# Gates of a channel mixer kept in blocks of 36 tokens and fetched for four groups of units at a time

**Profile.** How to read it: one execution, slowest core, us unless ns; L and a number is a source line. 1 busy time by engine, 2 the same in 40 slices (tenths; PEclk the granted TensorE clock), 3 DMA queues, 4 the chain that set the end, 5 groups by cost and what they waited for, 6 DMA issues and landing times. The chain is left out here.

```text
span 4201.7 us, 49863 instructions
## 1 busy us (share of the span) xinstructions
PE 3705.8 (88%) x17208; PEld 2789.5 (66%) x17208; DVE 2486.1 (59%) x5436; ACT 991.9 (24%) x2782; POOL 1505.6 (36%) x1332
## 2 busy tenths in 40 slices
PE   9798967777999989989999689958999899899996
PEld 4477854445877767767777445536777677677775
DVE  0155542332698888865555523355988988745556
ACT  0133202221222255520000122211212455300000
POOL 0021113331054566655545100000335665655542
PEclk9899878887999989989999899979999899899998
DMA  3100058885498999999999574414788999999996
GB/s 134 44 14 19 26 144 236 225 243 167 168 356 296 363 401 416 416 404 364 400 398 394 209 252 164 158 41 162 286 318 343 402 416 417 396 380 380 395 405 233
DMA packets 366291, 1154.18 MB, mean 275 GB/s; under 512 B 33602, under 2 KB 157139, under 8 KB 338074
## 3 DMA queue, kind: packets, MB, share of 16 engines
q0 software_dynamic: 159920, 570.80, 35.7%
q1 hardware_dynamic: 180330, 511.00, 33.3%
q10 hardware_dynamic: 25792, 69.21, 4.4%
HBM read 1084.85 MB, written 61.52 MB: 273 GB/s over the span
## 5 line engine op out<-in xcount | busy, mean ns | idle before, releaser
L2095 POOL DMA_INDIRECT peer_ru<-in_u_rows,peer_expert x512 | 768.4, 1501 | 1639.9 <-DVE peer_dot L2411 803.1
L2178 PE MATMUL peer_bank<-peer_xT,peer_u 128*128 128x288 f32 x4096 | 1034.7, 410 | 0.0
L2178 PEld LDWEIGHTS peer_bank<-peer_xT,peer_u 128*128 128x128 f32 x4096 | 777.7, 193 | 206.8 <-issue 0.8
L2411 DVE CUSTOM_DVE_ANT_0 peer_ru<-peer_ru,x 128x1024 f32<-128x1024 f32 x512 | 626.0, 1223 | 466.2 <-PE peer_bank L2233 424.4
L2401 DVE SCALAR_TENSOR_TENSOR y<-peer_rv,peer_weight,y 128x1024 f32<-128x1024 f32 x512 | 658.5, 1286 | 87.5 <-issue 52.8
L2103 POOL DMA_INDIRECT peer_rv<-in_v_rows,peer_expert x512 | 526.1, 1028 | 231.3 <-issue 145.7
L2233 PE MATMUL peer_bank<-peer_u 128*128 128x288 f32 x1408 | 354.0, 413 | 27.6 <-DMA peer_u<-in_v 27.6
L2255 ACT ACTIVATE peer_act_g<-peer_dot 128x1 f32<-128x1 f32 x512 | 103.3, 202 | 1146.0 <-DVE peer_dot L2411 1139.4
L2233 PE MATMUL peer_bank<-region 128*128 128x288 f32 x1408 | 345.0, 406 | 0.0
L2233 PEld LDWEIGHTS peer_bank<-peer_u 128*128 128x128 f32 x1408 | 271.3, 194 | 108.6 <-DMA peer_u<-in_v 33.3
L2233 PEld LDWEIGHTS peer_bank<-region 128*128 128x128 f32 x1408 | 267.5, 190 | 73.9
(11 more groups left out here) (528 smaller groups left out, 4759.8 us busy)
## 6 DMA issues: line engine op xcount, KB each, us to landing
peer_u<-in_uT SPq DMA_DIRECT2D x128, 1024.0 KB, 8.6
peer_u<-in_v SPq DMA_DIRECT2D x32, 2048.0 KB, 13.1
region<-in_v SPq DMA_DIRECT2D x32, 2048.0 KB, 12.2
mlstm_w_in<-in_w_in_o SPq DMA_DIRECT2D x30, 1792.0 KB, 7.3
mla_vals<-in_cache_ckv POOLq DMA_DIRECT2D x256, 128.0 KB, 4.5
peer_held<-in_wq SPq DMA_DIRECT2D x16, 2048.0 KB, 8.9
mla_keys<-in_keysT SPq DMA_DIRECT2D x176, 144.0 KB, 4.7
scratch_early<-peer_hidden ACTq DMA_DIRECT2D x44, 576.0 KB, 9.8
```

What stands on the lines that cost most here:

```text
L2095: pool.indirect_dma_start(ru[:, n % U_ROWS, :], None, u_rows, bass.IndirectOffsetOnAxis(ap=expert[:, T, k:k + 1], axis=0)).then_inc(ru_in[ ...
L2178: mm = mmul(bank[:, UNIT_BANKS[i], 0:TD], u[:, h % URING, i % 2, k, :], xT[:, k, :], start=k == 0, stop=k == KD - 1)
L2411: V.tensor_tensor_reduce(r, r, x[:, T, :], 1.0, 0.0, ALU.mult, ALU.add, dot[:, n:n + 1]).then_inc(dot_ok, 1)
```

**Timings so far.**

| what | value |
|---|---|
| time, median of 3 runs | 4216.13 us (4207.17 to 4224.51) |
| profiled execution: its own time, its span | 4204.34 us, 4201.7 us |
| granted TensorE clock, mean of the span | 0.928 |
| TensorE matmul busy | 3705.8 us (88%) |
| VectorE, ScalarE, GpSimd busy | 2486.1, 991.9, 1505.6 us |
| DMA queue of SyncE: packets, MB, share of 16 engines | 180330, 511.00, 33.3% |
| DMA queue of the row gathers | 159920, 570.80, 35.7% |
| DMA queue of ScalarE (stores of grids and activations) | 25792, 69.21, 4.4% |
| chain that ended last: sums line L2233, row gathers `peer_rv` | 10%, 5% of the span |

**Reference program.**

```python
def blk(xb):
    q = (xb @ wq).reshape(PEER_BLOCK, PEER_HEADS, PEER_QDIM)
    s1 = einsum('bhd,nd->bhn', q[..., :half], k1); s2 = einsum('bhd,nd->bhn', q[..., half:], k2)
    t1, i1 = top_k(s1, 16); t2, i2 = top_k(s2, 16)
    ...                          # the 16 best sums t1 + t2 of each head: idx, and gate = softmax(top)
    act = gelu(einsum('bd,bhkd->bhk', xb, u_tab[idx])) * gate
    return einsum('bhk,bhkd->bd', act, v_tab[idx])
```

**Change tried.** A block of `grids` holds 36 tokens instead of 24, so there are 8 blocks instead of 12 and each run of gates of one group and partition has 4 x 36 x 4 = 576 bytes instead of 384. One fetch brings the gates of four groups (2304-byte runs, 2304 KB) instead of two (768-byte runs, 1152 KB). One of the two gate buffers moves from the ring of U weights to the part of `held` that is free once groups 0 to 9 are summed, with `pad` behind it. Except for the first two, a fetch is issued behind the loads of the first group of the four before it, where it was issued ahead of the loads of the first group that uses it.

```diff
-BLK = 24
+BLK = 36
+QUAD = 4
 NBLK = TD // BLK
 MARKS = TD // 4
 PER_BLK = BLK // 4
+REGION = 10432
...
-        gates_late, w_late, pad = part([NBLK, 2 * GI * BLK]), part([GI, TD]), part([KD, P])
+        gates_late, w_late = part([NBLK, QUAD * GI * BLK]), part([GI, TD])
...
-        gates = [early[:, n_v:n_v + n_g].rearrange("p (b x) -> p b x", b=NBLK), gates_late]
-        w = [early[:, n_v + n_g:n_v + n_g + GI * TD].rearrange("p (j t) -> p j t", j=GI), w_late]
+        gates = [gates_late, held[:, 2 * D:2 * D + n_g].rearrange("p (b x) -> p b x", b=NBLK)]
+        pad = held[:, 2 * D + n_g:3 * D + n_g].rearrange("p (k x) -> p k x", k=KD)
+        w = [early[:, n_v:n_v + GI * TD].rearrange("p (j t) -> p j t", j=GI), w_late]
...
-                def load_gates(pair):
-                    if pair == 0:
+                def load_gates(quad):
+                    if quad == 0:
                         for i in range(2):
                             sp.wait_ge(sent_g[i], 16 * (NBLK // 2))
-                    elif pair >= 2:
-                        sp.wait_ge(weighed, 2 * GI * (pair - 1))
-                    lo = KEPT + 2 * pair
-                    n = (min(lo + 2, NGRP) - lo) * GI
+                    elif quad == 1:
+                        sp.wait_ge(sums, KD * KEPT)
+                    else:
+                        sp.wait_ge(weighed, QUAD * GI * (quad - 1))
+                    lo = KEPT + QUAD * quad
+                    n = (min(lo + QUAD, NGRP) - lo) * GI
...
                     elif g == 3:
                         load_w(KEPT)
-                    elif g == 4:
-                        load_gates(1)
                     elif g == 5:
                         load_w(KEPT + 1)
+                load_gates(1)
...
                 for g in range(KEPT + 2, NGRP):
-                    if (g - KEPT) % 2 == 0 and g >= KEPT + 4:
-                        load_gates((g - KEPT) // 2)
                     load_w(g)
                     load_v(g)
+                    quad, at = divmod(g - KEPT, QUAD)
+                    if quad and at == 0 and g + QUAD < NGRP:
+                        load_gates(quad + 1)
```

More of the change, by code:

```diff
@@ L1920, in peer @@
     n = str(layer)
-    with nc.sbuf_tensor("region" + n, [P, 10240], F32) as region, nc.sbuf_tensor("y" + n, [P, len(GTS), D], F32) as y:
+    with nc.sbuf_tensor("region" + n, [P, REGION], F32) as region, nc.sbuf_tensor("y" + n, [P, len(GTS), D], F32) as y:
         peer_mix(nc, "peer" + n, C, x, A["wq" + n], A["k1T" + n], A["k2T" + n], A["uT" + n], A["v" + n], A["u_rows" + n], A["v_rows" + n],
@@ L1936, in part @@
             used[0] += n
-            assert used[0] <= 10240
+            assert used[0] <= REGION
             if dt != F32:
@@ L1978, in peer_mix @@
         early = u[:, :, :, :, :].rearrange("p r a b c -> p (r a b c)")
-        n_v, n_g = GI * D, NBLK * 2 * GI * BLK
+        n_v, n_g = GI * D, NBLK * QUAD * GI * BLK
         v = [early[:, 0:n_v].rearrange("p (j x) -> p j x", j=GI), v_late]
-        gates = [early[:, n_v:n_v + n_g].rearrange("p (b x) -> p b x", b=NBLK), gates_late]
-        w = [early[:, n_v + n_g:n_v + n_g + GI * TD].rearrange("p (j t) -> p j t", j=GI), w_late]
+        gates = [gates_late, held[:, 2 * D:2 * D + n_g].rearrange("p (b x) -> p b x", b=NBLK)]
+        pad = held[:, 2 * D + n_g:3 * D + n_g].rearrange("p (k x) -> p k x", k=KD)
+        w = [early[:, n_v:n_v + GI * TD].rearrange("p (j t) -> p j t", j=GI), w_late]
         stats, mv = sb("stats", [P, TILES, 2, 6]), sb("mv", [P, 4, TILES, 2])
@@ L2055, in load_w @@
                     sp.dma_start(w[n % 2].rearrange("p a b -> p (a b)"), hidden_dram[g]).then_inc(h_in[n % 2], 16)
-                def load_gates(pair):
-                    if pair == 0:
+                def load_gates(quad):
+                    if quad == 0:
                         for i in range(2):
                             sp.wait_ge(sent_g[i], 16 * (NBLK // 2))
-                    elif pair >= 2:
-                        sp.wait_ge(weighed, 2 * GI * (pair - 1))
-                    lo = KEPT + 2 * pair
-                    n = (min(lo + 2, NGRP) - lo) * GI
-                    sp.dma_start(gates[pair % 2][:, :, 0:n * BLK], grids[:, :, lo * GI:lo * GI + n, :].rearrange("b p c t -> p b (c t)")).then_inc(g_in[pair % 2], 16)
+                    elif quad == 1:
[4 more added lines that the diff above has]
+                    n = (min(lo + QUAD, NGRP) - lo) * GI
+                    sp.dma_start(gates[quad % 2][:, :, 0:n * BLK], grids[:, :, lo * GI:lo * GI + n, :].rearrange("b p c t -> p b (c t)")).then_inc(g_in[quad % 2], 16)
                 for g in range(2, KEPT + 2):
@@ L2111, in _ @@
                     gather_v(n - LAG + V_ROWS)
-                pool.wait_ge(spread, MARKS)
-                for i in range(2):
-                    pool.wait_ge(sent_g[i], 16 * (NBLK // 2))
+                pool.wait_ge(sums, KD * KEPT)
                 nc.gpsimd.memset(pad, 0.0).then_inc(padded, 1)
@@ L2519, in weigh @@
                     n = g - KEPT
-                    pair = n // 2
-                    dve.wait_ge(g_in[pair % 2], 16 * (pair // 2 + 1))
+                    quad = n // QUAD
+                    dve.wait_ge(g_in[quad % 2], 16 * (quad // 2 + 1))
                     dve.wait_ge(h_in[n % 2], 16 * (n // 2 + 1))
@@ L2524, in weigh @@
                         w3 = w[n % 2][:, j, :].rearrange("p (b t) -> p b t", t=BLK)
-                        at = (n % 2 * GI + j) * BLK
-                        tt(w3, w3, gates[pair % 2][:, :, at:at + BLK], ALU.mult).then_inc(weighed, 1)
+                        at = (n % QUAD * GI + j) * BLK
+                        tt(w3, w3, gates[quad % 2][:, :, at:at + BLK], ALU.mult).then_inc(weighed, 1)
                 for n in (0, 2):
```

**Effect.** Slower: a run takes 0.59% more time than it did.

The changed kernel takes 4237.39 us (median of 9 runs, 4228.45 to 4247.79) against 4215.01 us before, measured beside it (9 runs): 1.0059 times as long, 95% interval 1.0047 to 1.0071. It is 0.59% slower, about 25 us by the ratio and 22 by the two medians.

What follows compares the result with a forecast made beforehand. Late V loads were taken to bound the dense units' second-product sums, at most about 35 us with slow groups. Perhaps 8 us of that would be won, all other work staying the same: 4208 us, between 4182 and 4240.

Steps and rivals of the forecast that it cites:

- same lateness at the same spacing: V loads in the sums: waits of 4.03 and 2.22 us stay once in four groups; gain perhaps 8 us of 35.
- What bounds the kernel there: Dense units' second product sums: only late V loads hold TensorE up, 27.6 us; with slow groups at most about 35 us.
- free little: DMA in the sums: same rate per share with gates (401 GB/s at 1.02) and hardly any (374 at 0.96).
- holds the queue for the same 11 us: Gate fetch ahead of V loads: 2304 KB at half the time per byte takes 11 us, once in four groups.
- The clock: Group after a wait in the sums: can take 17.46 us instead of 15.68, put down to a clock dip.
- The rival named: Double fetch holds the queue 22 us, some ten V loads 4 to 5 us later, about 4255 us; slower by over 0.5%: 0.19.

**Why the prediction was wrong.**

The main cause: one fetch for four groups puts 2304 KB of gates into the queue in one place, ahead of the next V load, which the double buffer can't ask for earlier. That load comes 3.7 to 7.1 us late once in four groups, TensorE waits and then runs part of a group at a lower granted clock, and afterwards the DMA is not full (share 0.88 to 0.93 over the next two groups). With the fetch cut into two halves by blocks of tokens, two groups apart, and nothing else changed in bytes, runs or buffers, the kernel took 4181.3 us; with the same two halves issued at once it took 4233.1, and the changed kernel 4237.4.

The prediction was 4208 us, a small gain, with a change within 0.5% as the likeliest outcome; the kernel lost 0.59%. The step that failed most is the "same lateness at the same spacing", below.

- **What bounds the kernel there: right.** It said that TensorE is held up only by late V loads, worth at most about 35 us with the slow groups behind them. With the fetch in four spread quarters of 2304-byte runs the sums of both layers took 1002.4 us instead of 1038.1: 35.7 us less, with 1.4 us of waits left.
- **Longer runs "free little", since the DMA moved the same rate per share with and without gates: wrong.** The window without gates was one in which the DMA was not full (share 0.96), so it could not show the rate that long runs reach. At equal places and equal bytes, quarters in runs of 2304 bytes took 4179.1 us and quarters in runs of 576 bytes 4213.0; halves in runs of 2304 and 1152 bytes took 4181.3 and 4203.7. A fetch of 1152 KB landed 7.6 to 9.3 us behind the V load ahead of it in runs of 2304 bytes, and mostly 10 to 13 us behind it in the 768-byte runs of the kernel before. At a share of 1.02 or 1.03 the DMA moved 413 to 415 GB/s with runs of 2304 bytes spread out, and 401 to 405 in the kernel before. These 2 to 3% of the 65 us that four groups take are 1.3 to 2 us, an estimate, and near the 2 to 3 us that the kernel before mostly waited in each four groups. The Trainium skill, "DMA: Bandwidth & Descriptors", section "Why small descriptors are slow (HBM only)", names a fixed cost per packet; the runs agree that 576- and 1152-byte runs cost more than 2304-byte ones, though they don't show what the cost consists of.
- **One fetch of 2304 KB "holds the queue for the same 11 us": mis-sized.** The prediction let runs of three times the length take half the time per byte. By its own difference of medians the fetch of 2304 KB (25.7 to 26.4 us) lies 13.5 to 14.2 us behind the V load ahead of it (12.2), where it was 11; fetch by fetch it landed 14.5 to 16.1 us behind that load, where one of 1152 KB had mostly taken 10 to 13 (medians 15.7 and 12.1). So twice the bytes took about 1.3 times as long, and not the same time. The waits grew by about as much, from mostly 2 to 3 us to mostly 5, but there are fewer of them: without those of group 12, 30.7 us in seven waits instead of 27.6 in eleven.
- **"The same lateness at the same spacing": the step that failed most.** The prediction counted one late load in four groups, as before, and so a gain of some 8 us. But the second fetch moved from the first ten groups, where little but V weights is loaded, to group 10, where the loads of activations for every group begin and the rows of the norm (2 x 512 KB) are fetched too. There the V load of group 12 was 7.0 and 7.1 us late, where the kernel before did not wait at all: 14.1 of the 17.2 us of added waits. Group 12 in the two layers before, and in the first layer after:

```profile
2025.19 15.68 PE L2233 MATMUL peer_bank<-peer_u 128*128 128x288 f32 x64
3836.33 15.68 PE L2233 MATMUL peer_bank<-peer_u 128*128 128x288 f32 x64
```

```profile
2034.36 17.43 PE L2236 MATMUL peer_bank<-peer_u 128*128 128x288 f32 x64 [6.98 <-DMA peer_u<-in_v]
```

With only half of that fetch in the same place, the waits there were 1.1 and 2.8 us. This share is read from the traces; no run moved the second fetch alone.

- **The clock: seen, but without a term for more of it.** The prediction named the slow group behind a wait and had it in the bound of 35 us, but priced a later load by its wait alone. Each of the eight waits of 3.7 to 7.1 us was followed by a group of 17.3 to 18.7 us instead of 15.68; behind one of them the granted clock was 0.50 for 6 us (1.2 instead of 2.4 GHz) and 0.91 on average over 34 us, and 1.00 ahead of it. Over both layers these groups cost 17.6 us more than at full clock, 9.5 us more than before; with the 17.2 us of waits that makes up the 26.8 us by which the sums grew.
- **The rival named, a double fetch that keeps its rate per byte and holds the queue for 22 us in one piece: right in kind**, too high in price with 4255 us, since the fetch took some 15.5 us.

So the change holds a gain and a loss. In the profiled executions two halves in runs of 2304 bytes, spread out, took 31 us off the sums of the kernel before (1038.1 to 1007.0). Of these, 22 us are the length of the runs alone (1028.8 us in halves of 1152-byte runs at the same places); the other 9 us come with the longer blocks, the new places and the new buffers together. Issuing four groups' gates at once costs 56 us of the sums (1007.0 to 1063.4 for the same two halves).

**What to carry to other kernels.**

When loads with a fixed deadline share a queue with a bulk prefetch, spread the prefetch's pieces over the deadlines. Lengthening its runs and enlarging the fetch are two changes, and here they had opposite signs. Cut a fetch along the dimension that keeps the runs long: cut by blocks of tokens the runs kept 2304 bytes; cut by units of experts they fell to 1152 or 576 bytes, and the kernel was 22 or 34 us slower. To see whether longer runs can help, compare rates in windows where the DMA is full (here a share of 1.02), and not in one where it has room.

**What the runs showed of the hardware.**

With 2304-byte runs spread out, the row gathers on the other queue landed later, and the kernel was faster all the same. From 3840 to 4140 us, with the fetch in four spread quarters, first in runs of 2304 bytes (4179.1 us) and then in runs of 576 (4213.0 us); the last number is the median us to landing:

```profile
peer_rv<-in_v_rows,peer_expert POOLq DMA_INDIRECT x59, 20.1
peer_ru<-in_u_rows,peer_expert POOLq DMA_INDIRECT x57, 19.7
```

```profile
peer_ru<-in_u_rows,peer_expert POOLq DMA_INDIRECT x58, 10.5
peer_rv<-in_v_rows,peer_expert POOLq DMA_INDIRECT x58, 10.5
```

In the kernel before they landed in 10.3 to 10.6 us, and in the changed kernel, which has runs of 2304 bytes too but four groups' gates at one place, in 10.1 to 10.7 us. So the length of the runs alone does not make the gathers late; what does stays open. The gathers have five buffers and no deadline in the sums, the V loads have two, which may be why the delay of the gathers is hardly felt. The Trainium skill, "DMA: Bandwidth & Descriptors", section "Queues, rings and completion order", says that a DMA engine takes turns between the queues packet by packet. No run here isolates that.

With 2304-byte runs spread out, four pieces of 576 KB did as well as two of 1152 KB (4179.1 and 4181.3 us). The Trainium skill, "DMA: Bandwidth & Descriptors", section "Rules for kernel authors", asks for at least 1 MiB per DMA for the most bandwidth; in this kernel pieces of about half that size lost nothing.
